# Moving constants' wait, gate-weight load, base factors and four weight subtractions in a DeltaNet stage

**Profile.** How to read it: one execution, slowest core, us unless ns; L and a number is a source line. 1 busy time by engine, 2 the same in 40 slices (tenths; PEclk the granted TensorE clock), 3 DMA queues, 4 the chain that set the end, 5 groups by cost and what they waited for, 6 DMA issues and landing times.

```text
span 1879.6 us, 30119 instructions
## 1 busy us (share of the span) xinstructions
PE 1786.1 (95%) x11147; PEld 1653.4 (88%) x11147; DVE 970.0 (52%) x1668; ACT 797.1 (42%) x1306; POOL 316.0 (17%) x297
## 2 busy tenths in 40 slices
PE   5999999999999999999999997989999989999997
PEld 3889999688678999997999995989888867999997
DVE  3434444798583444446444446768355547444444
ACT  1323332678654444325443324545433335443431
POOL 1100000378220000001000003444412132000000
PEclk8999999999999999999999998999999989999998
DMA  9673445764457344446444453334000034444541
GB/s 331 206 239 115 131 130 164 235 203 146 169 183 231 115 131 126 134 143 225 121 124 133 127 176 105 96 84 109 30 15 14 12 106 121 121 125 133 149 123 53
DMA packets 370260, 255.34 MB, mean 136 GB/s; under 512 B 9747, under 2 KB 350339, under 8 KB 370179
## 3 DMA queue, kind: packets, MB, share of 16 engines
q1 hardware_dynamic: 369392, 253.94, 44.4%
q10 hardware_dynamic: 787, 0.32, 0.1%
HBM read 251.60 MB, written 2.62 MB: 135 GB/s over the span
## 4 chain that ended last, share of the span: by engine, by line
PE 84%; DVE 5%; ACT 3%; DMA 2%; issue 2%; POOL 1%; SPq 1%; DVEq 0%; ACTq 0%; POOLq 0%
PE bank L1698 24%; PE bank L1700 24%; PE bank L1699 24%; PE bank L1767 2%; DMA mod_raw<-in_w_mod 2%; PE bank L1926 2%; POOL conv L658 1%; SPq L507 1%; PE bank L1938 1%; ACT diag L1029 1%; PE bank L1731 1%; PE bank L1907 1%; PE bank L2063 1%; DVE rstd L1165 1%; PE bank L1964 1%
## 5 line engine op out<-in xcount | busy, mean ns | idle before, releaser
L1698 PE MATMUL bank<-h_hi,w_hi 128*128 128x384 f32 x1920 | 656.4, 342 | 6.1 <-POOL h_lo L639 3.0
L1700 PE MATMUL bank<-h_hi,w_lo 128*128 128x384 f32 x1920 | 645.0, 336 | 0.0
L1699 PE MATMUL bank<-h_lo,w_hi 128*128 128x384 f32 x1920 | 644.6, 336 | 0.0
L1101 DVE TENSOR_TENSOR w_lo<-w_raw,w_hi 128x1024 fp32r<-128x1024 f32 x304 | 391.7, 1313 | 189.1 <-ACT w_hi L778 188.9
L778 ACT ACTIVATE w_hi<-w_raw 128x1024 fp32r<-128x1024 f32 x336 | 344.5, 1051 | 339.1 <-PE bank L1700 318.7
L1698 PEld LDWEIGHTS bank<-h_hi,w_hi 128*128 128x128 f32 x1920 | 362.4, 189 | 39.7 <-issue 28.3
L1699 PEld LDWEIGHTS bank<-h_lo,w_hi 128*128 128x128 f32 x1920 | 362.5, 189 | 0.4 <-issue 0.3
L1700 PEld LDWEIGHTS bank<-h_hi,w_lo 128*128 128x128 f32 x1920 | 362.1, 189 | 0.0
L1698 PE MATMUL bank<-act_hi,w_hi 128*128 128x384 f32 x704 | 236.7, 336 | 0.0
L1700 PE MATMUL bank<-act_hi,w_lo 128*128 128x384 f32 x704 | 236.2, 335 | 0.0
L1699 PE MATMUL bank<-act_lo,w_hi 128*128 128x384 f32 x704 | 236.2, 335 | 0.0
(11 more groups left out here) (346 smaller groups left out, 1757.3 us busy)
## 6 DMA issues: line engine op xcount, KB each, us to landing
w_raw<-in_ffn_w_in SPq DMA_DIRECT2D x176, 512.0 KB, 4.7
mod_raw<-in_w_mod SPq DMA_DIRECT2D x132, 512.0 KB, 5.4
w_raw<-in_ffn_w_out SPq DMA_DIRECT2D x64, 448.0 KB, 3.4
w_raw<-in_ffn_w_out SPq DMA_DIRECT2D x32, 512.0 KB, 3.7
w_raw<-in_dn_w_in SPq DMA_DIRECT2D x32, 512.0 KB, 4.0
w_raw<-in_cv_w SPq DMA_DIRECT2D x24, 512.0 KB, 4.1
mod_early<-in_w_mod SPq DMA_DIRECT2D x12, 512.0 KB, 9.6
w_raw<-in_dn_w_out SPq DMA_DIRECT2D x8, 512.0 KB, 3.9
```

Source lines behind the costliest of these rows:

```text
L1101: dve.tensor_tensor(w_lo[:, slot], w_raw[:, slot], w_hi[:, slot].bitcast(F32), ALU.subtract).then_inc(w_lo_ready, 1)
L1698: pe.matmul(ps, w_hi[:, w_slot, k], a_hi, start=start, stop=False)
L1699: pe.matmul(ps, w_hi[:, w_slot, k], a_lo, start=False, stop=False)
L1700: return pe.matmul(ps, w_lo[:, w_slot, k], a_hi, start=False, stop=stop)
```

**Starting point.**

| what | before |
|---|---|
| median of three runs | 1882.1 us |
| profiled execution | 1881.32 us, span 1879.6 us |
| TensorE busy | 1786.1 us, 95% |
| VectorE, ScalarE, GpSimd busy | 52%, 42%, 17% |
| TensorE in the chain that ended last | 84% of the span |
| 1145.9 to 1155 us (last modulation slices, stage's start) | DMA share 0.92, 308 GB/s |
| 1154 to 1159.6 and 1159.6 to 1165.05 us | TensorE 4.88 and 0.00 us busy, granted clock 0.70 in both |
| 1340 to 1354 us (head 0 begins) | GpSimd 13.36 of 14 us busy, TensorE 9.60 |
| 1376 to 1390 us (head 1 to 2) | GpSimd 0.00 of 14 us, TensorE 12.69 |
| one unit: from the small products behind one input unit to those behind the next, in the chain | 1190.80 to 1195.63, 4.83 us |
| w_lo subtraction, mean of one | VectorE 1313 ns (L1101), GpSimd 2408 ns (L709) |

**Task.**

```python
def run_trunk(x, cond, dn_state, on_grid, ...):
    for l in range(DEPTH):                        # DEPTH = 2
        m = adaln_params(cond, w_mod[l], b_mod[l])
        y = swiglu_ffn(modulate(x, m, 0), ffn_w_in[l, 0], ffn_w_out[l, 0])
        x = layer_norm(DEEPNORM_ALPHA * x + 0.5 * m[:, :, 2] * y, ln_g[l, 0], ln_b[l, 0])
        h = modulate(x, m, 1)
        ...                                       # l = 0: conv_module, l = 1: deltanet_mixer
        x = layer_norm(DEEPNORM_ALPHA * x + m[:, :, 5] * y, ln_g[l, 1], ln_b[l, 1])
        y = swiglu_ffn(modulate(x, m, 2), ffn_w_in[l, 1], ffn_w_out[l, 1])
        x = layer_norm(DEEPNORM_ALPHA * x + 0.5 * m[:, :, 8] * y, ln_g[l, 2], ln_b[l, 2])

def deltanet_mixer(h, w_in, conv_w, a_log, dt_bias, norm_g, w_out, s0):
    proj = h @ w_in                               # 1024 -> 4096 + 32 gate columns
    qkv = jax.nn.silu(dwconv_seq(proj[..., :n_qkv], conv_w))
    z = proj[..., n_qkv:n_qkv + DN_VD]
    ab = proj[..., n_qkv + DN_VD:]
    ...
    log_alpha = -jnp.exp(a_log) * jax.nn.softplus(ab[:, :, :2] + dt_bias)
    beta = jax.nn.sigmoid(ab[:, :, 2:])
    o_f, s_f = delta_rule_chunked(q, k, v, log_alpha[0], beta[0], s0[:, 0])
    o_b, s_b = delta_rule_chunked(rev(q), rev(k), rev(v), rev(log_alpha[1]), rev(beta[1]), s0[:, 1])
    o = rms_norm(o_f + rev(o_b), norm_g) * jax.nn.silu(z)
    return o @ w_out, ...

def delta_rule_chunked(q, k, v, log_a, beta, s0):
    ...                                           # a_mat = beta * (k k^T) * decay, strictly lower
    sol = lax.linalg.triangular_solve(eye + a_mat, rhs, left_side=True, lower=True, unit_diagonal=True)
    ...                                           # then a scan over chunks
```

**Change tried.** The gate weights w_ab get a place of their own and are fetched in the feed-forward stage ahead (s = 3), with a semaphore of their own. The last modulation slices are fetched ahead of the wait for the mean and of the small loads. TensorE awaits dn_consts behind units 0 and 1 instead of ahead of them. spread_factors goes from n = 12 to 13, base_products from 13 to 14, turn_base from 15 to 16, store_base from 16 to 17, and the solve starts at 18 instead of 17, with its last two columns behind the loop. VectorE instead of GpSimd makes w_lo of the first four output units: three around the first differences and one behind the heads.

```diff
         square = sb("square", [P, 4, T])
         k_head = sb("k_head", [P, T])
         rstd = sb("rstd", [P, T])
+        w_ab = sb("w_ab", [P, KC, 4 * H])
...
             rnorms_hi = sb("rnorms_hi", [P, 2, T], F32R, region)
             rnorms_lo = sb("rnorms_lo", [P, 2, T], F32R, region)
             l2_eps = sb("l2_eps", [P, 1], F32, region)
-            w_ab = sb("w_ab", [P, KC, 4 * H], F32, region)
             w_ab_hi = sb("w_ab_hi", [P, KC, 4 * H], F32R, region)
             w_ab_lo = sb("w_ab_lo", [P, KC, 4 * H], F32R, region)
             norm_g = sb("norm_g", [P, 1], F32, region)
...
         qk_summed = sem("qk_summed")
         norm_root = sem("norm_root")
         rnorm_step = sem("rnorm_step")
+        w_ab_in = sem("w_ab_in")
         w_ab_ready = sem("w_ab_ready")
         ab_ready = sem("ab_ready")
         ab_copied = sem("ab_copied")
...
         SQUARE_Q_AT = 11
         BASE_TURNED = (2, 3, 5, 7)
         SOLVED_TURNED = (2, 3, 4, 5)
-        POOL_LOWERS = (RING, DN_BLOCKS + RING)
+        POOL_LOWERS = (RING, DN_BLOCKS)
         SOLVE_STEPS = 2 * (BASE - 2) + 1
         GATE_A_BETA = 5
         LAST_UNIT = UNIT0[stages - 1] + UNITS[stages - 1]
...
                         sp.wait_ge(mod_used, KC * 9 * DEPTH)
                         for row, src in ((last_g, ln_g), (last_b, ln_b)):
                             sp.dma_start(row, src[s // 3, s % 3].partition_broadcast(P)).then_inc(last_gb_in, 16)
+                    if s == 3:
+                        sp.dma_start(w_ab[:, :, :], dn_w_in[0, :, DN_BLOCKS * P:].rearrange("(k p) m -> p k m", p=P)).then_inc(w_ab_in, 16)
                     wv = ffn_of(s)[1].rearrange("(k p) m -> p k m", p=P)
                     with sp.Fori(0, 2) as i:
                         for q in range(12):
...
                     wv = dn_w_in[0].rearrange("(k p) m -> p k m", p=P)
                     for j in range(RING):
                         load_unit(u0 + j, j, wv[:, :, BLOCK_ORDER[j] * P:(BLOCK_ORDER[j] + 1) * P])
+                    load_norm_slices(mod_norm_chunk[3], 0)
                     sp.wait_ge(mean_ready, s)
-                    sp.dma_start(w_ab[:, :, :], dn_w_in[0, :, DN_BLOCKS * P:].rearrange("(k p) m -> p k m", p=P)).then_inc(dn_small_in, 16)
                     sp.dma_start(dt_a[:, 0, :], dn_dt_bias[0].rearrange("d h -> (d h)").partition_broadcast(P)).then_inc(dn_small_in, 16)
                     sp.dma_start(dt_a[:, 1, :], dn_a_log[0].rearrange("d h -> (d h)").partition_broadcast(P)).then_inc(dn_small_in, 16)
                     sp.dma_start(norm_g[:, :], dn_norm_g.rearrange("a p -> p a")).then_inc(dn_small_in, 16)
-                    load_norm_slices(mod_norm_chunk[3], 0)
                     for n in range(RING, DN_BLOCKS):
                         load_unit(u0 + n, n % RING, wv[:, :, BLOCK_ORDER[n] * P:(BLOCK_ORDER[n] + 1) * P])
                     wv = dn_w_out[0].rearrange("(k p) m -> p k m", p=P)
...
                     lower_w(n)
                 pool.wait_ge(unit_used, UNIT0[4] + DN_BLOCKS)
                 expand(1, 1)
-                for n in range(DN_BLOCKS, end):
-                    lower_w(n)
                 with pool.Fori(1, H // 2) as i:
                     for p in range(2):
                         pool.wait_ge(head_done, 2 * i + p)
...
                                    ACT.Copy).then_inc(v_stored, 1)
                 def gates_exp():
+                    act.wait_ge(dn_small_in, 48)
                     act.activation(exp_a[:, 0, :], dt_a[:, 1, :], ACT.Exp).then_inc(gate_a, 1)
                     act.wait_ge(gate_v, 2)
                     act.activation(soft[:, :, :], pre[:, :, :], ACT.Abs).then_inc(gate_a, 1)
...
                         root(0)
                     if n == 12:
                         base_exponentials()
-                    if n == 16:
+                    if n == 17:
                         store_base()
                     if n == 21:
                         root(1)
...
                 squares(norm_of(s), r)
                 if s == 3:
-                    act.wait_ge(dn_small_in, 64)
+                    act.wait_ge(w_ab_in, 16)
                     act.activation(w_ab_hi[:, :, :], w_ab[:, :, :], ACT.Copy).then_inc(w_ab_ready, 1)
                 for o in range(KC):
                     act.wait_ge(normed, KC * s + o + 1)
...
                         base_differences()
                     if n == 12:
                         base_factors()
-                    if n == 13:
+                    if n == 14:
                         base_products()
                     if n == 15:
                         rnorm_of(0)
-                    if n == 17:
+                    if n == 18:
                         dve.wait_ge(base_stored, 4)
-                    if 17 <= n:
-                        solve_base(2 * (n - 17) + 1, 2 * (n - 17) + 3)
+                    if 18 <= n:
+                        solve_base(2 * (n - 18) + 1, 2 * (n - 18) + 3)
+                solve_base(13, BASE - 1)
                 dve.wait_ge(solve_step, SOLVE_STEPS - 1)
                 dve.memset(solved_blocks.rearrange("m b i c -> m b (i c)")[:, :, 0:BASE * BASE:BASE + 1], 1.0).then_inc(solve_step, 1)
                 rnorm_of(1)
...
                 scale_k(0, 0)
                 scale_q(0)
-                for d in range(2):
-                    differences(0, 0, d)
+                differences(0, 0, 0)
+                dve.wait_ge(w_lo_ready, u0 + DN_BLOCKS)
+                lower_w(u0 + DN_BLOCKS, 0)
+                differences(0, 0, 1)
                 select(1)
+                lower_w(u0 + DN_BLOCKS + 1, 1)
+                lower_w(u0 + DN_BLOCKS + 2, 2)
                 matrix(0, 0)
                 with dve.Fori(0, H // 2 - 1) as i:
                     for p in range(2):
...
                 for p in range(2):
                     head(H - 2 + p, p, p == 0, False)
+                lower_w(u0 + DN_BLOCKS + 3, 3)
                 dve.wait_ge(head_done, H + 1)
                 for h in range(H):
                     dve.wait_ge(o_squared, h + 1)
...
                         if o < KC - 1 and u0 + 2 * KC + o + RING < LAST_UNIT:
                             lower_w(u0 + 2 * KC + o + RING, o % RING)
                 elif s == 4:
-                    dve.wait_ge(w_lo_ready, u0 + POOL_LOWERS[1])
                     for o in range(KC):
                         add_gated(unit_used, u0 + DN_BLOCKS + o + 1, o, bank[2 + o % 2])
                         if o < KC - 1 and u0 + DN_BLOCKS + o + RING < LAST_UNIT:
...
                         spread_g()
                     if n == 11:
                         turn_k_norm()
-                    if n == 12:
+                    if n == 13:
                         spread_factors()
-                    if n == 15:
+                    if n == 16:
                         turn_base()
                     if V_AT + 2 <= n < V_AT + H + 2:
                         turn_v(n - V_AT - 2)
...
                         k_products(0, 0)
                 pe.wait_ge(w_ab_ready, 2)
+                units_of_input(u0, ((0, bank[0]), (1, bank[1])), h_lo_ready, KC * 4, gates=bank[5][0:4 * H, 0:T])
                 pe.wait_ge(dn_consts, DN_CONSTS)
-                units_of_input(u0, ((0, bank[0]), (1, bank[1])), h_lo_ready, KC * 4, gates=bank[5][0:4 * H, 0:T])
                 beside(1)
                 for n in range(2, DN_BLOCKS):
                     if n < Z_AT + 2:
```

More of the change, by code:

```diff
@@ L333, in program @@
         inv_begun = sem("inv_begun")
-        v_beta_ready = sem("v_beta_ready")
         p_ready = sem("p_ready")
```

**Effect.** New time over old: 0.988, so faster.

The changed kernel takes 1858.98 us (median of four runs, 1856.92 to 1863.85) against 1882.38 us before (four runs, 1877.23 to 1884.95): the ratio is 0.988 with a 95% interval of 0.9865 to 0.9894. The profiled execution after took 1857.85 us, span 1856.1 us (1879.6 us before, so 23.5 us less).

A forecast was written before the change was run, and what follows sets the result against it. The prediction took TensorE, busy 95% of the span, as the bound, so only its standing still pays: 5.4 + 0.7 + 4.5 + 3.1 + 1.3 = 15 us, giving 1867 us, between 1861 and 1874 us.

The forecast's parts named there:

- The start: Start of the DeltaNet stage: the wait for masks (5.4 us) and sooner modulation slices (0.7 us) should be gained.
- the wait for GpSimd's masks: Stage start: TensorE's 5.46 us wait, moved behind units 0 and 1, which need no mask, should vanish: 5.4 us.
- taking the gate weights' load away: Stage start, DMA 92% busy: may bring the last modulation slices sooner, 0.5 to 1 us, counted as 0.7.
- The base factors: TensorE's 4.9 us wait for VectorE's row factors: one unit (4.83 us) later they should be just ready, 4.5 us.
- Head 0: First product to transposes, 11.9 us against 8.75 in head 3: 3.1 us gained without GpSimd's subtractions, plus 1.3 for clock.
- perhaps 2 more from a steadier clock: Head 0: possible gain behind the wait, beyond the 3.1 us, entered in the sum as 1.3 us.
- VectorE's own subtractions: Some 1.3 us each, claimed to fall into VectorE's idle time beside the last input units.
- The turn that the forecast feared: Late third VectorE subtraction delays head 0's matrix, base work holds up ScalarE and v: 1886 us; slower had chance 0.02.

**Why the prediction was right in its places and wrong in its size.**

The change made the kernel 23.4 us faster (1882.38 to 1858.98 us, ratio 0.988, 0.9865 to 0.9894), because it takes away three stretches in which TensorE, busy 95% of the time, stood still, and with each the lower clock that TensorE ran at behind it. By marks in the two traces the start of the DeltaNet stage gave 10.5 us, the base factors 6.3 and head 0 6.3 us. Of these 23.2 us some 13.8 are the standing still itself, 7.6 the lower clock and 1.8 a transfer that arrives sooner. The forecast, 15 us (6.1, 4.5 and 4.4), named these three places and no other, and TensorE's standing still as what they cost. That held; its 15 us were too little in all three places, above all because it priced the clock at 1.3 us.

**The start, forecast at 6.1 us, gave 10.5 us.** The forecast counted the wait for GpSimd's masks at its length, 5.4 us, and 0.7 us for taking the gate weights' load away from the last modulation slices, which it would let arrive sooner. The first was sized right for itself, the second was too small, and the clock stood in no term.

- The wait itself was sized right: 5.46 us. But the masks are a barrier at a nearly fixed time (21.5 to 23.4 us behind the mean's last product in all profiles), so its worth depends on how early TensorE gets there. With the wait alone put back into the changed kernel TensorE stood still for 6.93 us and the start grew by 8.4 us; that kernel took 1870.93 us. The terms of the sum were not independent.
- The modulation slices were held up by the gate weights' load more than thought. TensorE is ready for the units 14.4 instead of 18.0 us behind the mean's last product: 1.8 us since the last slice comes sooner, and 1.8 us since the products behind it run at the full clock. With the fetch of the gate weights and the order of the loads put back the start was 3.56 us longer (1864.01 us in all), with the order alone put back 0.61 us (1861.47 us). So it is the 128 KB of gate weights, fetched in 128-byte pieces, and hardly the order, that cost 2.95 us. The Trainium skill ("DMA: Bandwidth & Descriptors", Why small descriptors are slow) says that each small piece from HBM carries a fixed overhead. The trace agrees for the load itself: with it put back, the DMA was 86% busy at 134 GB/s while the gate weights arrived, and moved 434 GB/s at a share of 1.08 with the slices. It does not show why the slices came late: the first was issued 2.9 us behind the mean's last product with the load and 2.8 without, and in the 3 us from there on the DMA moved only 12, 51 and 37 GB/s with the load. That step is open. That it is the small pieces is likely, since at 434 GB/s 128 KB would take 0.3 us (an estimate), but no run fetched the same bytes in larger pieces.
- From the units' first product to the turning of the gate columns it takes 18.9 instead of 20.4 us, since the clock no longer falls during the wait. That it is the clock was shown with the wait put back but filled with products whose results nobody uses: 18.8 us, with the granted clock at 1.00, where the unfilled wait gave 20.1 us and 0.50.

**The base factors, forecast at 4.5 us, gave 6.3 us.** The forecast moved the factors' products one unit later, where the factors "should be just ready": they were, with 0.8 us of wait left of 4.9, and the waits for v fell from 1.9 to 0.8 us as well. Waits alone give the forecast's size, some 4.8 us; the other 1.5 us are what TensorE did at the lower clock behind the wait, which the forecast put at nothing (the spreading of the factors took 2.69 us before and 1.53 after). With the former unit numbers put back the kernel took 1865.19 us, and the stretch from the gate columns to head 0 was 7.1 us longer.

**Head 0, forecast at 4.4 us, gave 6.3 us.** The forecast put VectorE's two slow multiplications down to GpSimd's subtractions beside them and took 3.1 us for the wait; that was near: TensorE stood still for 3.5 us. The "perhaps 2 more from a steadier clock", counted as 1.3 us, were 2.8 us; the granted clock was 0.50 and then 0.66 in the 7.8 us behind the wait before, and is 1.00 after. With the four subtractions back on GpSimd the kernel took 1865.94 us and head 0 27.65 instead of 21.18 us: two multiplications of VectorE took 4.91 us beside them and 0.75 us without. The Trainium skill ("SBUF — State Buffer", SBUF: two separate sides) says that VectorE, when it reads two SBUF inputs, and a GpSimd operation that reads SBUF exclude each other for a whole instruction. The trace agrees: the multiplications took 2.44 and 2.55 us beside GpSimd subtractions of 2.37 to 2.53 us, and a multiplication with one input in PSUM took its usual 0.54 us beside the same work. VectorE's own subtractions, 1.3 us each, cost nothing that can be seen: TensorE's first product of head 0 still waited for ScalarE alone (0.86 us, before and after).

**The step that failed** is thus the price of a wait: the forecast took its length, with nothing for the clock at the start and at the base factors and 1.3 us in head 0. Of the 8.2 us between the sum of 15 and the traces' 23.2 us, some 6.3 us are products run at the lower clock (3.3 at the start, 1.8 of them behind the late slices and 1.5 behind the masks; 1.5 at the base factors; 2.8 in head 0; less the 1.3 that were counted); 1.1 us are the slices that come sooner, and 0.7 us are waits that were slightly longer than taken. The split of the base factors' and head 0's part into wait and clock is read from rows, not from a run that holds the clock alone; for the masks' wait at the start a run shows it. The turn that the forecast feared, VectorE's third subtraction coming late and the later base work holding up ScalarE, did not come: TensorE waited for neither in head 0, and 0.8 us in all for v.

**What to carry to other kernels.**

Where TensorE is the bound, price a stall at its length plus what the next products lose: here 1.2 to 3.0 us behind each stall of 3.5 to 7 us, read off the granted clock in the stretch behind it. That loss does not grow with the stall: it was 2.8 and 3.0 us behind 3.5 us, 1.5 and 2.3 behind 4.9, and 1.2 to 1.5 behind 5.5 and 6.9. Waits on a chain are not a list of prices to add: a barrier that comes at a fixed time swallows whatever is won ahead of it, so remove the barrier first, and test each part by putting it back into the whole. Keep a load in small pieces, as the 128 KB of gate weights here, out of the stretch in which a large transfer is awaited, and keep GpSimd's long passes over SBUF away from VectorE's products of two SBUF tiles that lie on the path.

**What was not expected of the hardware.**

The clock fell after a stretch in which TensorE was only partly busy (0.39 us in 1152 to 1154 us, 1.04 in the 2 us ahead of it), where its longest wait was 1.94 us. In the run with the masks' wait filled it fell to 0.50 at about 1308 to 1312 us while TensorE was busy without a break, and cost 1.6 us; no other profile has that. A load of 128 KB in 128-byte pieces cost the work behind it 2.95 us, though it landed in 2.4 us itself and the slices behind it were issued as early as without it. And GpSimd's building of the same masks ended 21.5 us behind the mean's last product in three of the eight profiles, 22.5 in one and 23.2 to 23.4 in four; the last select but one alone took 0.26, 0.41 or 1.20 us. No run here tells why.
